# Two weighed groups of the down phase used where they were made, and a later start of VectorE's slots

### Which function is being tuned?

```python
def block(hb):                                   # hb: tokens x 1024
    q = rms_norm(jnp.einsum('td,dq->tq', hb, w_query)..., qnorm_g)
    ...
    sc, ci = lax.top_k(cand, PEER_TOPK)          # 16 experts of 16384 for each of 8 heads
    e = (jnp.take_along_axis(i1, ci // PEER_TOPK, axis=-1) * PEER_NKEYS
         + jnp.take_along_axis(i2, ci % PEER_TOPK, axis=-1))
    g = jax.nn.softmax(sc, axis=-1)...
    a = jax.nn.gelu(jnp.einsum('td,ted->te', hb, u[e]), approximate=False)
    return jnp.einsum('te,ted->td', (g * a), v[e])
```

### What was edited?

Groups 31 and 30 become the second and third of the down phase, and TensorE reads their weights from `w_up`, where the up phase made them; they are neither stored nor loaded again. Group 21 comes fourth, from memory; the first group that VectorE weighs in its slot is the fifth. The loads of v for the second and third group, and the high and low parts of the second, are moved ahead of the up phase's end (`AT_SECOND`). Slots of gathered rows start with the fifth group, 7 behind a weighed group and 4 behind the others. The first 16 element gathers are issued one at a time, each when the one before has landed, with rows between them.

```diff
--- before.py
+++ after.py
@@ -46,14 +46,18 @@
 TSLOTS = SSLOTS + H * TOPK
 BATCH = 8
 KEPT = P + DB
+ALONE = 2 * BATCH
 
 EARLY = 20
 NEARLY = (NG - EARLY) * GC
-ORDER = [EARLY, EARLY + 1]
+INPLACE = (NG - 1, NG - 2)
+ORDER = [EARLY, *INPLACE, EARLY + 1]
 for pair in range(EARLY // 2):
-    ORDER += [2 * pair, 2 * pair + 1, EARLY + 2 + pair]
+    ORDER += [2 * pair, 2 * pair + 1] + ([EARLY + 2 + pair] if EARLY + 2 + pair not in INPLACE and EARLY + 2 + pair < NG else [])
+assert sorted(ORDER) == list(range(NG))
 WEIGHED = [g >= EARLY for g in ORDER]
-TILE_ROWS = [0, 0] + [6 if early else 4 for early in WEIGHED[2:]]
+STORED = [g >= EARLY and g not in INPLACE for g in ORDER]
+TILE_ROWS = [0] * 4 + [7 if weighed else 4 for weighed in WEIGHED[4:]]
 TILE_FIRST = [min(TSLOTS, sum(TILE_ROWS[:j])) for j in range(NG + 1)]
 assert TILE_FIRST[NG] == TSLOTS and TSLOTS % BATCH == 0
 
@@ -63,6 +67,7 @@
 AT_GATES = 27
 AT_V = 77
 AT_PREPARE = 112
+AT_SECOND = NKEYS - 3
 U_LOW_AT = {17: (0, 0), 18: (0, 2), 22: (1, 0), 23: (1, 2), 25: (2, 0), 26: (2, 2), 29: (3, 0), 30: (3, 2), 33: (4, 0), 34: (4, 2)}
 
 
@@ -531,7 +536,7 @@
                 if g >= 2:
                     sp.wait_ge(w_prod, NEARLY + GC * (g - 1))
                 else:
-                    sp.wait_ge(w_stored[1 - g], 16 * (NG - EARLY) // 2)
+                    sp.wait_ge(w_used, 2 + g)
                 sp.wait_ge(a_stored[g % 2], 16 * (g // 2 + 1))
                 sp.dma_start(a_in[g % 2][:, :, :], d_act[g]).then_inc(aa_in[g % 2], 16)
 
@@ -541,7 +546,9 @@
                     "a p e t -> p a e t")).then_inc(gg_in[two % 2], 16)
 
             def load_w(j):
-                if j >= 2:
+                if j == 3:
+                    sp.wait_ge(a_made, NKEYS - GC)
+                elif j > 3:
                     sp.wait_ge(w_used, j - 1)
                 g = ORDER[j] - EARLY
                 sp.wait_ge(w_stored[g % 2], 16 * (g // 2 + 1))
@@ -568,18 +575,19 @@
                     load_v(0)
                 if n % GC == 1 and n // GC + 1 >= EARLY + 2 and n // GC + 1 < NG:
                     load_gates_up(n // GC + 1)
-                if n % GC == 2 and n // GC - 1 >= EARLY:
+                if n % GC == 2 and n // GC - 1 >= EARLY and n // GC - 1 not in INPLACE:
                     store_w(n // GC - 1)
                 if n == AT_PREPARE:
                     load_w(0)
                 if n == NKEYS - GC - 2:
                     sp.wait_ge(ulo_done, 4 * (NG - 1))
                     load_v(1)
-            sp.wait_ge(a_made, NKEYS)
-            load_w(1)
+                    load_v(2)
+                if n == NKEYS - 2:
+                    load_w(3)
             load_gates(0)
-            store_w(NG - 1)
-            for j in range(2, NG):
+            load_v(3)
+            for j in range(4, NG):
                 load_v(j)
                 if WEIGHED[j]:
                     load_w(j)
@@ -690,6 +698,9 @@
                 b = s // BATCH
                 if s % BATCH == 0 and b >= 2:
                     pool.wait_ge(t_weighed, b - 1)
+                if s >= 1 and s < ALONE:
+                    before = (s - 1) // BATCH
+                    pool.wait_ge(t_dots_in[before % 2], 16 * (BATCH * (before // 2) + (s - 1) % BATCH + 1))
                 pool.indirect_dma_start(t_dots[:, s:s + 1], None, d_acts, bass.IndirectOffsetOnAxis(
                     ap=t_arow[:, s:s + 1], axis=0)).then_inc(t_dots_in[b % 2], 16)
 
@@ -706,11 +717,12 @@
             for b in range(2):
                 pool.wait_ge(as_stored[b], 16 * (NG // 2))
                 pool.wait_ge(a_stored[b], 16 * (EARLY // 2))
-            for s in range(BATCH):
+            slot_dot(0)
+            pool.wait_ge(w_prod, NEARLY)
+            for s in range(1, BATCH):
                 slot_dot(s)
-            pool.wait_ge(w_prod, NEARLY)
-            for s in range(4, TROWS):
-                slot_row(s)
+                if s + 3 < TROWS:
+                    slot_row(s + 3)
             for s in range(BATCH, 2 * BATCH):
                 slot_dot(s)
             for s in range(TROWS, TSLOTS):
@@ -985,9 +997,10 @@
                     w_high_up(n - 1 - EARLY * GC)
                 if n == AT_PREPARE - 4:
                     v_high(0)
+                if n == AT_SECOND:
+                    act.wait_ge(ulo_done, 4 * NG)
+                    v_high(1)
             w_high_up(NEARLY - 1)
-            act.wait_ge(ulo_done, 4 * NG)
-            v_high(1)
             for j in range(2, NG):
                 v_high(j)
                 if not WEIGHED[j]:
@@ -1693,10 +1706,11 @@
                     w_low_up(i - 2)
                 if n == AT_PREPARE:
                     prepare_weighed(0)
+                if n == AT_SECOND + 1:
+                    prepare_weighed(1)
             weigh_up(NEARLY - 1)
             w_low_up(NEARLY - 2)
             w_low_up(NEARLY - 1)
-            prepare_weighed(1)
             for j in range(2, NG):
                 if WEIGHED[j]:
                     prepare_weighed(j)
@@ -2064,8 +2078,11 @@
             pe.wait_ge(gl_ev, NQUADS)
             for g in range(NG):
                 pe.wait_ge(vlo_done, g * GC + GC)
-                if WEIGHED[g]:
-                    pe.wait_ge(ww_in[g % 2], 16 * sum(WEIGHED[g % 2:g + 1:2]))
+                w_now = w_up[ORDER[g] % 2] if ORDER[g] in INPLACE else w_hl[g % 2]
+                if ORDER[g] in INPLACE:
+                    pe.wait_ge(wlo_done, GC * (ORDER[g] - EARLY + 1))
+                elif STORED[g]:
+                    pe.wait_ge(ww_in[g % 2], 16 * sum(STORED[g % 2:g + 1:2]))
                 else:
                     pe.wait_ge(wlo_done, NEARLY + GC * (ORDER[g] + 1))
                 for m in ((4, 5, 6, 7, 0, 1, 2, 3) if g == 0 else range(KT)):
@@ -2073,7 +2090,7 @@
                         pe.wait_ge(a_gelu, NKEYS - 1 + m // 2)
                     for c in range(GC):
                         for x, (w, z) in enumerate(((v_hi, 0), (v_hi, 1), (v_lo, 0))):
-                            mm = pe.matmul(ybank[m][:, 0:DENSE], w[g % 2][:, c, m * P:(m + 1) * P], w_hl[g % 2][:, z, c, :],
+                            mm = pe.matmul(ybank[m][:, 0:DENSE], w[g % 2][:, c, m * P:(m + 1) * P], w_now[:, z, c, :],
                                            start=(g == 0 and c == 0 and x == 0),
                                            stop=(g == NG - 1 and c == GC - 1 and x == 2))
                     if g == NG - 1:
```

### What does the profiler show before the change?

The page is one execution under the profiler, slowest core; times in us unless marked ns, Lnnn a source line. Parts: engine busy times, 40 slices in busy tenths (PEclk is TensorE's granted clock), DMA queues, the critical chain, the costliest instruction groups (busy, mean ns, idle before and its releaser), DMA issues.

```text
span 1829.5 us, 31084 instructions
## 1 busy us (share of the span) xinstructions
PE 1786.0 (98%) x12753; PEld 1320.3 (72%) x12753; DVE 1218.6 (67%) x2611; ACT 574.1 (31%) x986; POOL 488.0 (27%) x515
## 2 busy tenths in 40 slices
PE   8999999979999999999999999999989999999999
PEld 6743445768888888888888888888856666666665
DVE  7558787565999984655556333345349787888894
ACT  1012234411234223444334333343232333333330
POOL 0000200000365650000000000000168777777740
PEclk9999999999999999999999999999999999999999
DMA  4422622002122333465455755555499999999981
GB/s 168 106 91 93 221 93 93 1 3 116 47 93 93 140 140 140 186 231 214 195 199 202 263 205 174 179 185 198 154 381 373 388 377 381 377 378 372 377 359 65
DMA packets 116813, 368.26 MB, mean 201 GB/s; under 512 B 12104, under 2 KB 72760, under 8 KB 104896
## 3 DMA queue, kind: packets, MB, share of 16 engines
q1 hardware_dynamic: 90992, 291.17, 42.4%
q0 software_dynamic: 25680, 75.10, 11.3%
HBM read 301.35 MB, written 64.88 MB: 200 GB/s over the span
## 4 chain that ended last, share of the span: by engine, by line
PE 85%; DVE 10%; DMA 2%; issue 1%; SPq 1%; ACT 1%; DVEq 0%; ACTq 0%
PE psum L2025 34%; PE psum L2076 25%; PE psum L1722 21%; PE psum L2046 2%; DVE u_lo L1462 1%; DMA a_in<-d_act 1%; DMA d_w<-w_up 1%; PE psum L1728 1%; PE psum L1851 1%; SPq L528 0%; DVE rest L1389 0%; DMA xT<-in_xT 0%; PE psum L1874 0%; PE psum L1770 0%; PE psum L1820 0%
## 5 line engine op out<-in xcount | busy, mean ns | idle before, releaser
L2076 PE MATMUL psum<-w_hl,v_hi 128*128 128x384 bf16 x2048 | 501.3, 327 | 5.4 <-DVE w_hl L1652 5.4
L2025 PE MATMUL psum<-h_hi,u_hi 128*128 128x260 bf16 x2048 | 394.8, 274 | 3.3 <-DVE u_lo L1462 2.5
L2025 PE MATMUL psum<-h_lo,u_hi 128*128 128x260 bf16 x2048 | 394.6, 274 | 0.0
L2025 PE MATMUL psum<-h_hi,u_lo 128*128 128x260 bf16 x2048 | 394.4, 274 | 0.0
L699 POOL DMA_INDIRECT trow<-in_v,t_lists x136 | 170.0, 1250 | 658.7 <-ACT act_f L918 588.1
L2076 PE MATMUL psum<-w_hl,v_lo 128*128 128x384 bf16 x1024 | 335.2, 327 | 0.0
L2076 PEld LDWEIGHTS psum<-w_hl,v_hi 128*128 128x128 bf16 x2048 | 200.8, 98 | 138.8 <-DVE v_lo L1619 6.2
L1462 DVE TENSOR_TENSOR u_lo<-u_raw,u_hi 128x1024 bf16<-128x1024 f32 x128 | 154.3, 1219 | 209.0 <-ACT u_hi L906 209.0
L918 ACT ACTIVATE act_f<-psum 128x520 f32<-128x520 f32 x128 | 77.3, 604 | 467.9 <-PE psum L2025 467.9
L2025 PEld LDWEIGHTS psum<-h_lo,u_hi 128*128 128x128 bf16 x2048 | 198.4, 97 | 31.2
L2025 PEld LDWEIGHTS psum<-h_hi,u_lo 128*128 128x128 bf16 x2048 | 198.3, 97 | 31.0
(11 more groups left out here) (381 smaller groups left out, 1838.3 us busy)
## 6 DMA issues: line engine op xcount, KB each, us to landing
u_raw<-in_uT SPq DMA_DIRECT2D x32, 2048.0 KB, 9.4
v_raw<-in_v SPq DMA_DIRECT2D x32, 2048.0 KB, 15.2
wr<-in_w SPq DMA_DIRECT2D x13, 2048.0 KB, 7.5
d_gate<-stage SPq DMA_DIRECT2D x12, 2048.0 KB, 7.5
d_act<-act_f SPq DMA_DIRECT2D x20, 768.0 KB, 3.9
g_in<-d_gate SPq DMA_DIRECT2D x10, 1536.0 KB, 24.0
a_in<-d_act SPq DMA_DIRECT2D x20, 768.0 KB, 14.4
g_up<-d_gate SPq DMA_DIRECT2D x12, 768.0 KB, 10.4
```

What stands on the lines that cost most here:

```text
L2025: mm = pe.matmul(upair[n % 2][:, f, 0:HALF], w[g % 2][:, k, c * P:(c + 1) * P], hs[:, k, halves[f]], start=(k == 0 and x == 0), stop=(k == ...
L2076: mm = pe.matmul(ybank[m][:, 0:DENSE], w[g % 2][:, c, m * P:(m + 1) * P], w_hl[g % 2][:, z, c, :], start=(g == 0 and c == 0 and x == 0), s ...
```

### How fast was the old version?

| what | us |
|---|---|
| time, median of 3 runs (lowest to highest) | 1838.3 (1837.56 to 1838.52) |
| the profiled execution's own time | 1831.33 |
| its span | 1829.5 |
| TensorE busy in it | 1786.0 (98%) |
| VectorE busy in it | 1218.6 (67%) |
| ScalarE busy | 574.1 (31%) |
| GpSimd busy | 488.0 (27%) |

### What did the forecast say?

The prediction took TensorE to set the time. From 1838.3 us it took off 5.4 us of TensorE's waits and 2.0 us of low clock, giving 1830.9 us; it expected 1831 us, between 1826 and 1839 us.

### What happened to the run time?

Slower: a run takes 0.78% more time than it did.

The changed kernel took 1847.53 us (median of 10 runs, 1844.15 to 1857.88), the kernel before 1836.26 us beside it: a ratio of 1.0078, 95% interval 1.0056 to 1.0099. It is slower by 0.8%.

What follows compares the result with a forecast made beforehand.

Steps and rivals of the forecast that it cites:

- The gathers' pacing and the fewer bytes: GpSimd's paced element gathers, and two stores and two reloads of 768 KB dropped: counted as nothing, since TensorE waits for neither.
- slack for VectorE: Steady down phase: VectorE's work on a group it weighs is about 8.4 of 15.6 us, so a 7 us wait is hidden.
- The gain itself: Third and fourth down groups: TensorE's waits of 5.4 us and the low clock's 2.0 us go, giving 1830.9 us.
- The way to a slower kernel: Saturated transfers fall 3% behind over 24 groups, costing TensorE 10 to 12 us, time about 1843 us; slower given 0.14.

### Why was the prediction wrong?

The prediction expected 1831 us, between 1826 and 1839 us, 7.4 us less than the kernel before; the changed kernel took 1847.53 us, 11.3 us more than the kernel before beside it.

**The main cause.** The changed kernel is slower because the first 16 element gathers are issued one at a time (the pacing). GpSimd stands idle 54.1 us in those waits. With them taken out and all else kept, the kernel takes 1827.76 us instead of 1847.53 us and TensorE's waits in the down phase fall from 23.7 us to none; with them and the new order of the first gathers put alone into the kernel before, that one goes from 1836.45 to 1867.4 us. The chain of work that ended last says the same, here from 1310 to 1760 us of the changed kernel: three quarters of it are GpSimd's gathers and the landing of elements, and TensorE's work in the down phase is a twentieth:

```profile
by line: POOL trow L710 28.8%; POOL t_dots L704 28.4%; DMA t_dots<-d_acts,t_lists 18.9%; issue 15.0%; PE psum L2093 5.0%; PE psum L2039 2.0%; DVE v_lo L1632 0.8%; DVE w_hl L1665 0.4%; DVE w_f L1658 0.4%; ACT act_f L930 0.1%; DVE t_wts L1673
```

**The step that failed** was "The gathers' pacing and the fewer bytes I count as nothing, since TensorE waits for neither." TensorE waited for no gather before because GpSimd ran ahead: it stood idle for full row buffers. VectorE runs its slots of gathered rows ahead of the next group's weighing, so the path gather, slot, weighing, TensorE was always there with slack in it. This slack, GpSimd's lead, can be read, and could have been before the change: in the profile of the kernel before, GpSimd waits 24.7 + 6.9 = 31.6 us for free buffers, and in the changed kernel without the pacing 26.1 us. Pacing of 54.1 us goes 28 us beyond those 26.1 us. Between those two kernels the down phase, from its first matmul to its last, is 532.7 us long instead of 501.5 us (1318.7 to 1851.4 us with the pacing and 1320.9 to 1822.4 us without it, in the profiles), 31.2 us more, of which 23.7 us are TensorE's waits. These 31.2 us are those of a long execution of the changed kernel (1856.91 us against 1828.14 us); between the medians it is 19.8 us. The other 7.5 us fit the low clock behind the waits: after the wait of 8.90 us the granted clock is 0.50 from 1436 to 1440 us and 0.72 in the next 4 us:

```profile
1432.00:1436.00 4.00, 0.00 (x0) 0.00 (x0) 4.00 (x7) 1.75 (x3) 3.39 (x3) 0.50 0.44 136
1436.00:1440.00 4.00, 3.04 (x10) 1.50 (x11) 3.84 (x6) 3.08 (x4) 3.39 (x3) 0.50 0.65 209
1440.00:1444.00 4.00, 4.00 (x19) 2.12 (x18) 3.90 (x5) 0.52 (x1) 3.09 (x4) 0.72 0.97 412
```

The prediction's slack for VectorE was too large as well. It took 8.4 us of work for each weighed group of 15.6 us and called a wait of 7 us hidden, but it left out the slots: without the pacing VectorE is busy for 86 of the 100 us from 1400 us on, so it has 14 us to wait in 100. In the changed kernel it waits 73 us in the 380 us from 1380 us on, 19 us in 100, nearly all of it for gathers.

**Why it never catches up.** The new slots take 15 rows and 15 elements in three groups of 15.6 us, 64 gathers in 100 us. From 1406 to 1800 us GpSimd has no wait but the 0.3 us of every issue, and it issues 61 to 63 in 100 us; without the pacing the most it did was 64. The kernel before wanted 28 in three groups, 60 in 100 us, and had 5 to 7 us to spare about every 100 us, where GpSimd stood idle for full buffers. So a delay beyond the lead isn't made good: VectorE's waits for elements come again and again from 1402 us to 1727 us, up to 8.45 us at once, and TensorE's second-longest wait, 8.01 us, comes at 1737 us.

**The gain itself was rightly foretold.** TensorE's waits of 5.4 us at the third and fourth group and the 2 us of low clock behind them were to go, for 1838.3 - 7.4 = 1830.9 us. Without the pacing nothing of them is left, TensorE is at full clock through the place, the down phase is 8.5 us shorter in the profile (501.5 against 510.0 us), and the time is 8.7 us below the kernel before beside it (1827.76 against 1836.45 us; the ratio's interval allows 4.4 to 10.3 us). The 7.4 us lie well within that.

**The way to a slower kernel** that the prediction named was that 15 rows in three groups instead of 14 ask more of transfers that are already saturated (385 GB/s were wanted), that they fall behind, and that the time comes to about 1843 us. That is near the measured time by luck, as the reason was wrong. In the changed kernel the transfers carried less than before (350 and 370 GB/s in the two stretches of 100 us from 1400 us); without the pacing they carried 377 and 388 GB/s with the same 15 rows, and TensorE didn't wait. Waits of up to 5.9 us for activations were hidden there.

**How late is too late.** With 7 of the 15 waits (27.5 us, about the 26.1 us that GpSimd could spare) the kernel takes 1829.65 us and TensorE waits 0.6 us. With one wait of GpSimd for TensorE's fifth group added to that, 54.3 us of delay in all, it takes 1857.93 us and TensorE waits 28.2 us. Between 27.5 and 54 us nothing was measured.

### What carries over to other kernels?

An engine that nobody waits for may still have only a finite lead: read from the trace how long it idles for full buffers, up to the first use of what it makes above all, and hold every wait that you add to it against that number. Then look at its rate: if the new schedule asks as many operations of it as it can issue, a delay beyond the lead isn't made good. Pacing that is meant to leave room for other transfers should end before the lead does.

### What did the runs show of the hardware?

One gather by indirect DMA occupied GpSimd for 0.95 us with 0.30 us behind it when VectorE was idle (as at 1405.78 us of the changed kernel, where VectorE stood waiting), for 1.08 us at 1440.55 us, beside VectorE's additions of rows (SCALAR_TENSOR_TENSOR), and for 1.77 us beside VectorE's TENSOR_TENSOR operations in a row. The timeline of the changed kernel around one such gather:

```profile
1430.98 1.22 DVE L1632 TENSOR_TENSOR v_lo<-v_raw,v_hi 128x1024 bf16<-128x1024 f32 x1
1431.25 1.77 POOL L710 DMA_INDIRECT trow<-in_v,t_lists  x1 [0.30 <-issue]
1432.11 0.55 DVE L1658 TENSOR_TENSOR w_f<-a_in,g_in 128x384 f32<-128x384 f32 x1
```

So GpSimd, with nothing to wait for, issued 61 to 64 gathers in 100 us here, one in 1.56 to 1.64 us, and not the 80 that 1.25 us each would give. The Trainium skill's "SBUF — State Buffer", section "SBUF: two separate sides", says that GpSimd and VectorE share one pair of SBUF ports, and that GpSimd can't write the descriptors of its own transfers while VectorE runs an operation in one of its two-port modes. The longer gathers beside VectorE's work agree with that, but no row shows the mode of an operation, and no run here took VectorE's work away to show the cause.

An element gather moves 128 elements of 4 bytes, yet beside the loads of v GpSimd waited up to 14.12 us for one to land, and 54.1 us for 15 of them.
